# Residual and output gate moved into the PSUM sums of the expert stage, with another routing and loading order

## What was changed

`gate2` is multiplied onto the rows of each turn (VectorE, before the rows are split into a high and a low part) and onto the shared expert's down weights (GpSimd, which then also makes their low part). `x` is added to the PSUM banks by four products with the identity in the second Q turn. After the last turn, one multiplication by `final_g` per half is left; ScalarE takes the squares of the banks themselves. In routing, the steps of the two token blocks are interleaved, the counting products stand between the products of the shared expert, and the shared expert's down products move behind the first turn's gate and up products. SyncE waits for the shared down products only ahead of the second pair's down weights, issues the third pair's gate and up ahead of those, and issues the loads of a Q turn alternately. The test for rows past capacity is read in turn 4.

```diff
 N_QUAD = KINDS.count("Q")
+X_TURN = KINDS.index("Q", KINDS.index("Q") + 1)
 TURN_OF = [t for t, (_, places, _, _, _) in enumerate(TURNS) for _ in range(len(places) // 2)]
+
+
+def load_order():
+
+    loads = []
+    for kind, places, load, _, _ in TURNS[1:]:
+        loads += [("gate_up", load, None), ("down", load, 0)]
+        if kind == "Q":
+            loads.append(("gate_up", load + 1, None))
+        loads.append(("down", load, 1))
+        if kind == "Q":
+            loads += [("down", load + 1, 0), ("down", load + 1, 1)]
+    second = loads.index(("gate_up", 2, None))
+    loads.insert(1, loads.pop(second))
...
             sp.wait_ge(M.lo_g, 2 * G_SH + 2)
             load_gate_up(0, (0, 1))
             sp.wait_ge(M.lo_d, D_SH + 1)
-            load_pair_down(0, (0, 1))
+            for j in range(2):
+                load_down_of(0, j, j)
             sp.wait_ge(M.used_g, 2 * G_SH + 2)
-            sp.wait_ge(M.used_d, D_SH + 2)
             sp.wait_ge(ordered, 1)
-            for _, places, load, _, _ in TURNS[1:]:
-                ids = [sp.value_load(order_i[0:1, i:i + 1], min_val=0, max_val=E - 1) for i in places]
-                for k in range(len(places) // 2):
-                    load_gate_up(load + k, ids[2 * k:2 * k + 2])
-                for k in range(len(places) // 2):
-                    load_pair_down(load + k, ids[2 * k:2 * k + 2])
+            ids = {}
+            for what, load, j in LOADS:
+                if load not in ids:
+                    places = TURNS[TURN_OF[load]][1]
+                    part = places[:2] if load == TURNS[TURN_OF[load]][2] else places[2:]
+                    ids[load] = [sp.value_load(order_i[0:1, i:i + 1], min_val=0, max_val=E - 1) for i in part]
+                if what == "gate_up":
+                    load_gate_up(load, ids[load])
+                else:
+                    if load == 1:
+                        sp.wait_ge(M.used_d, D_SH + 2)
+                    load_down_of(load, j, ids[load][j])
+                if load == 7 and j == 1:
+                    past_sp = rows_past(sp)
...
             block_roots(1)
+            pool.wait_ge(M.landed_d[D_SH % 2], 16)
+            pool.wait_ge(in_["mods"], 512)
+            shared_d = raw_d[:, D_SH % 2, :].rearrange("p (c n) -> p c n", c=2)
+            link(pool.tensor_tensor(shared_d, shared_d, gate2.unsqueeze(1).to_broadcast([P, 2, D]), ALU.mult))
+            shared_scaled = steps[0]
+            pool.wait_ge(M.hi_d, D_SH + 1)
+            pool.tensor_tensor(d_lo[:, :], raw_d[:, D_SH % 2, :], d_hi[:, :].bitcast(F32), ALU.subtract).then_inc(M.lo_d, 1)
             double_roots()
...
-                        act.wait_ge(y_ps, 4 * s + 2 * m + 2)
-                        act.activation(y_hi[:, m * 512:(m + 1) * 512], bank(5 + m), ACT.Copy).then_inc(y_a, 1)
+                        act.wait_ge(y_g, 2 * s + m + 1)
+                        act.activation(y_hi[:, cols(m)], y_gated[:, cols(m)], ACT.Copy).then_inc(y_a, 1)
 
                 def body(s):
...
+            hi_down(D_SH)
             act.wait_ge(rt_ps, 1)
             act.activation(score_t, bank(7)[0:E, 0:T], ACT.Sigmoid).then_inc(rt_sc, 1)
-            hi_down(D_SH)
-            act.wait_ge(M.used_g, 2 * G_SH + 2)
             for b in range(TB):
-                act.activation(silu[:, b, :], bank(4 + b)[:, 0:FF], ACT.Silu).then_inc(M.silu_done, 1)
+                act.wait_ge(h_ready, 4 + b + 1)
+                act.activation(tok[0][:, b, :, :], h_chunks[:, b, :, :], ACT.Copy).then_inc(tok_hi, 1)
             sparse_phase()
 
...
-            if_over(act, over)
+            with act.If(past_act > 0):
+                over()
             split_hi(G_FF1, 0, True)
-            split_hi(G_FF1, 1, True)
             for b in range(TB):
                 for m in range(2):
-                    for j, t in enumerate((x, h)):
-                        act.wait_ge(x_ready, 2 + 4 * b + 2 * m + j + 1)
-                        square_half(2, 4 * b + 2 * m + j, t[:, b, cols(m)], 52 + 4 * b + 2 * m + j)
-            transposed(3)
+                    if b == 0:
+                        act.wait_ge(half_sum, m + 1)
+                    else:
+                        act.wait_ge(summed, N_TURN)
...
                 def rows_down(s):
 
                     for m in range(2):
+                        dve.wait_ge(y_ps, 4 * s + 2 * m + 2)
+                        dve.tensor_tensor(y_gated[:, cols(m)], bank(5 + m), gate2[:, cols(m)], ALU.mult).then_inc(y_g, 1)
                         dve.wait_ge(y_a, 2 * s + m + 1)
-                        hi, lo = (t[:, m * 512:(m + 1) * 512] for t in (y_hi, y_lo))
-                        dve.tensor_tensor(lo, bank(5 + m), hi.bitcast(F32), ALU.subtract).then_inc(y_v, 1)
+                        dve.tensor_tensor(y_lo[:, cols(m)], y_gated[:, cols(m)], y_hi[:, cols(m)].bitcast(F32), ALU.subtract)\
+                            .then_inc(y_v, 1)
...
+            for step in (choice, tops, group_sums, group_max, group_taken, group_in, group_penalty, masked_choice, expert_max,
+                         expert_taken, expert_in, taken_scores, score_sum, score_inverse):
+                both(step)
+            weights(0)
+            weights(1).then_inc(rt_sel, 1)
...
-            by_place = bank(4)[:, 0:P].rearrange("p (b e) -> p b e", b=TB)
+            dve.tensor_scalar(order_i[:, :], bank(7)[0:1, P:P + E], -1.0, None, ALU.add).then_inc(ordered, 1)
+            by_place = bank(7)[:, 0:P].rearrange("p (b e) -> p b e", b=TB)
             link(dve.tensor_copy(row_of[:, :, :], by_place))
             pick_rows(0)
-            tok_rest(1).then_inc(tok_lo, 1)
+            tok_rest(1, 1).then_inc(tok_lo, 1)
+            gate(M, 0, 0)
             sparse_phase()
 
...
+            with dve.If(past_dve > 0):
+                over()
 
             dve.wait_ge(in_["gains"], 80)
-            for b in range(TB):
+            def final_part(b):
+
                 for m in range(2):
-                    n = cols(m)
-                    if (b, m) == (0, 0):
-                        dve.wait_ge(half_sum, 1)
-                        dve.wait_ge(y_v, 2 * N_TURN)
-                    elif (b, m) == (0, 1):
-                        dve.wait_ge(half_sum, 2)
-                    else:
-                        dve.wait_ge(summed, N_TURN)
-                    link(dve.tensor_tensor(pending[:, b, n], bank(2 * b + m), gate2[:, n], ALU.mult))
-                    dve.tensor_tensor(x[:, b, n], x[:, b, n], pending[:, b, n], ALU.add).then_inc(x_ready, 1)
-                    dve.wait_ge(x_ready, 2 + 4 * b + 2 * m + 1)
-                    if (b, m) == (0, 0):
-                        dve.wait_ge(summed, N_TURN)
-                    dve.tensor_tensor(h[:, b, n], x[:, b, n], final_g[:, n], ALU.mult).then_inc(x_ready, 1)
+                    dve.wait_ge(ss_a, SUMS[2] + 4 * b + m + 1)
+                    dve.tensor_tensor(x[:, b, cols(m)], bank(2 * b + m), final_g[:, cols(m)], ALU.mult).then_inc(x_ready, 1)
 
             def normed(k, b, gain):
 
...
@@ -1756,7 +1852,8 @@
             def twice_normed(b):
 
                 roots(2, b)
-                scaled(h[:, b, :], h[:, b, :], 2 + b, pre1).then_inc(h_ready, 1)
+                dve.wait_ge(summed, N_TURN)
+                scaled(h[:, b, :], x[:, b, :], 2 + b, pre1).then_inc(h_ready, 1)
 
             def add_normed(k, base, gain, factor):
...
+            final_part(0)
+            split_lo(G_FF1, 0, True)
             twice_normed(0)
-            split_lo(G_FF1, 0, True)
-            transposed(3, qs=(0,))
+            final_part(1)
+            transposed(3, qs=(0, 1))
             twice_normed(1)
-            transposed(3, qs=(1, 2, 3))
+            transposed(3, qs=(2, 3))
             split_lo(G_FF1, 1, True)
...
+                            pe.wait_ge(xg_rest, 2)
                     if s:
                         pe.wait_ge(sp_gate, s)
+                    if s == X_TURN:
+                        for b in range(TB):
+                            for m in range(2):
+                                pe.matmul(bank(2 * b + m), ident, x[:, b, cols(m)], start=False, stop=False, skip_group_check=True)
                     rows_gate_up(s)
+                    if s == 0:
+                        pe.wait_ge(M.at_lo, D_SH + 1)
+                        pick_t(0)
+                        for b in range(TB):
+                            down(M, D_SH, b)
...
                     if more:
                         fill(2 * s + 4)
+                    if s == N_TURN - 1:
+                        pe.wait_ge(y_v, 2 * s)
+                        rows_t(s)
                     if s:
                         scatter(s - 1)
                     if s + 1 < N_TURN:
                         pick_t(s + 1)
-                    rows_t(s)
+                        rows_t(s)
                     if more:
...
-            gate_up(M, G_SH, 0, 0)
-            gate_up(M, G_SH, 0, 1)
-            pe.wait_ge(rt_sel, 1)
```

(118 more changed lines are left out.)

187 lines of the change are left out of this document (104 added, 83 removed).

## What the kernel has to compute

```python
x = x + gate1[:, None, :] * (merged @ w_out[l])
h2 = modulate(rms_norm(x, norm2_g[l]), shift2, scale2)
y = moe_ffn(h2.reshape(b * s, d), w_router[l], router_bias[l], w_gate_e[l], w_up_e[l],
            w_down_e[l], w_gate_sh[l], w_up_sh[l], w_down_sh[l]).reshape(b, s, d)
x = x + gate2[:, None, :] * y
return rms_norm(x, final_g)
...
scores = jax.nn.sigmoid((xt @ w_router).astype(jnp.float32))
choice = scores + router_bias.astype(jnp.float32)
grp_score = jnp.sum(lax.top_k(grp, 2)[0], axis=-1)
_, gidx = lax.top_k(grp_score, TOPK_GROUPS)
_, eidx = lax.top_k(jnp.where(emask, choice, NEG), TOPK_EXPERTS)
...
ye = swiglu(xt[rows], w_gate_e[e], w_up_e[e], w_down_e[e]) * wr[:, None]
acc.at[rows].add(ye.astype(acc.dtype))
...
return routed + swiglu(xt, w_gate_sh, w_up_sh, w_down_sh)
```

## Baseline

| what | before |
|---|---|
| median of 3 runs | 1350.91 us |
| the profiled execution, its own time | 1351.17 us |
| its span in the trace | 1349.4 us |
| TensorE matmuls busy | 1214.6 us (90%) |
| VectorE busy | 554.2 us (41%) |
| ScalarE busy | 452.0 us (33%) |
| GpSimd busy | 45.6 us (3%) |
| mean granted TensorE clock | 0.954 |
| moved in slices 10 to 21 of 40 (33.7 us each), counted from 0 | 376 to 422 GB/s |
| moved in slices 24 to 28 | 187 to 198 GB/s |

### Profiler output for the unedited kernel

The page is one execution under the profiler, slowest core; times in us unless marked ns, Lnnn a source line. Parts: engine busy times, 40 slices in busy tenths (PEclk is TensorE's granted clock), DMA queues, the critical chain, the costliest instruction groups (busy, mean ns, idle before and its releaser), DMA issues.

```text
span 1349.4 us, 16311 instructions
## 1 busy us (share of the span) xinstructions
PE 1214.6 (90%) x6501; PEld 841.4 (62%) x6504; DVE 554.2 (41%) x805; ACT 452.0 (33%) x657; POOL 45.6 (3%) x66
## 2 busy tenths in 40 slices
PE   3799999879799789969999869999989988899998
PEld 0677677765344335424554328888879866688886
DVE  0545545674111112211121146464456654544444
ACT  1345445242111112201222134444445544444443
POOL 1000000000000000000000020020010001000000
PEclk9799999979899889979999979999999978899999
DMA  9986565548999999999999996555525106355540
GB/s 345 374 292 241 217 222 185 209 165 331 376 422 420 393 422 421 421 387 422 421 421 421 417 331 196 187 187 187 198 100 187 63 1 210 122 199 189 187 152 32
DMA packets 115087, 360.03 MB, mean 267 GB/s; under 512 B 14995, under 2 KB 62404, under 8 KB 83980
## 3 DMA queue, kind: packets, MB, share of 16 engines
q1 hardware_dynamic: 113360, 352.71, 69.1%
q10 hardware_dynamic: 1340, 2.94, 0.6%
q0 software_dynamic: 320, 3.46, 0.6%
HBM read 355.89 MB, written 4.50 MB: 267 GB/s over the span
## 4 chain that ended last, share of the span: by engine, by line
PE 80%; DMA 9%; DVE 5%; ACT 3%; issue 1%; POOL 1%; SPq 1%; ACTq 0%; DVEq 0%; POOLq 0%
PE bank L1943 30%; PE bank L2120 16%; PE bank L2047 9%; DMA ring<-in_w_up_e 6%; PE bank L2145 5%; PE bank L1994 5%; PE bank L2097 3%; PE bank L2157 3%; DMA att<-in_buckets 1%; PE bank L2212 1%; DMA raw_g<-in_w_in 1%; PE bank L1959 1%; PE bank L2234 1%; DVE g_lo L1243 1%; PE bank L2036 1%
## 5 line engine op out<-in xcount | busy, mean ns | idle before, releaser
L1243 DVE TENSOR_TENSOR g_lo<-raw_g,g_hi 128x2048 fp32r<-128x2048 f32 (+2 forms) x88 | 201.8, 2295 | 119.1 <-ACT g_hi L798 62.4
L2120 PE MATMUL bank<-ring,xg 128*64 128x512 f32 (+1 forms) x1152 | 211.9, 636 | 41.6 <-DMA ring<-in_w_up_e 41.6
L1943 PE MATMUL bank<-g_hi,xt_hi 128*128 128x512 f32 (+1 forms) x592 | 240.1, 406 | 5.8 <-DVE xt_lo L1859 2.2
L1943 PE MATMUL bank<-g_hi,xt_lo 128*128 128x512 f32 (+1 forms) x592 | 232.7, 393 | 0.0
L1943 PE MATMUL bank<-g_lo,xt_hi 128*128 128x512 f32 (+1 forms) x592 | 232.4, 392 | 0.0
L2120 PEld LDWEIGHTS bank<-ring,xg 128*64 128x64 f32 (+1 forms) x1152 | 65.6, 133 | 184.5 <-issue 184.5
L1943 PEld LDWEIGHTS bank<-g_hi,xt_hi 128*128 128x128 f32 x592 | 113.0, 191 | 35.7 <-issue 10.2
L1943 PEld LDWEIGHTS bank<-g_hi,xt_lo 128*128 128x128 f32 x592 | 112.6, 190 | 24.1
L1943 PEld LDWEIGHTS bank<-g_lo,xt_hi 128*128 128x128 f32 x592 | 112.9, 191 | 21.2
L2145 PE MATMUL bank<-ring,a_t 128*64 128x512 f32 (+1 forms) x576 | 102.2, 597 | 1.4 <-DVE pickT L1346 0.9
L1388 DVE SCALAR_TENSOR_TENSOR arena<-arena,w_row_of,bank 128x256 f32<-128x256 f32 x28 | 13.5, 481 | 218.4 <-ACT arena L918 214.3
(11 more groups left out here) (347 smaller groups left out, 1579.9 us busy)
## 6 DMA issues: line engine op xcount, KB each, us to landing
ring<-in_w_gate_e SPq DMA_DIRECT2D x64, 1024.0 KB, 12.5
ring<-in_w_up_e SPq DMA_DIRECT2D x64, 1024.0 KB, 16.5
ring<-in_w_down_e SPq DMA_DIRECT2D x64, 1024.0 KB, 15.5
raw_g<-in_ffn_w_gu SPq DMA_DIRECT2D x44, 1024.0 KB, 8.5
raw_g<-in_w_in SPq DMA_DIRECT2D x26, 1024.0 KB, 7.0
raw_d<-in_ffn_w_down SPq DMA_DIRECT2D x22, 1024.0 KB, 4.9
ada_d<-in_w_ada SPq DMA_DIRECT2D x16, 1024.0 KB, 5.0
raw_g<-in_w_out SPq DMA_DIRECT2D x8, 1024.0 KB, 5.1
```

The lines of the kernel that those rows point to most:

```text
L1243: dve.tensor_tensor(lo, raw, hi.bitcast(F32), ALU.subtract).then_inc(S.lo_g, 1)
L1943: last = pe.matmul(out_, src[s][:, c, b * P:(b + 1) * P], w((g_hi, g_lo)[m], i), start=start and i == 0 and k == 0, stop=stop and i == len ...
L2120: last = pe.matmul(bank(4)[r, :].rearrange("p (g n) -> p g n", g=2), xg[:, s // 2 % 2, c, at_:at_ + r.stop - r.start], gate_up_raw(pair, j ...
```

## Timing with the edit

New time over old: 1.0126, so slower.

The changed kernel takes 1369.07 us, the median of 4 runs (1367.36 to 1369.6), against 1350.53 us of 4 runs of the kernel before: the ratio is 1.0126, 95% interval 1.0104 to 1.0148. By this ratio it is some 17 us slower, by the two medians 18.5 us, where 9.5 us less had been forecast. The profiled execution has a span of 1367.2 us, 17.8 us more than before.

What follows compares the result with a forecast made beforehand. The prediction took the expert stage to be paced by transfers, at about 420 GB/s in most slices. Start 4 to 5 us, Q turns about 3 and end 2 made about 9.5 us won: 1341.5 us, range 1334.5 to 1347.

Steps and rivals of the forecast that it cites:

- The start of the weight stream: Start of expert stage: second pair's load issued near 304 us, 7 us earlier; 4 to 5 us counted as won.
- The premise behind that step: Expert stage: transfers set the pace, so time is won where the stream of expert weights starts earlier or has fewer holes.
- The rival named for the slower side: Routing: sigmoid waits behind GpSimd's slow scaling, routing 8 us later, other gains 2 us: 1357 us; slower overall given 0.05.
- TensorE's products before its second turn: Early expert stage: same products to do, gate and up ending perhaps 2 us earlier than 336.5 us, limiting the start's gain.
- Alternating the loads of a Q turn: Q turns: queues get a down matrix while gate and up wait for their slot; closing holes worth about 3 us.
- The end of the expert stage: After the last turn: one weight split moves behind the squares (1.9 us), gating and adding go; normed rows 2 us earlier.
- The extra VectorE work of each turn and the four identity products: Expert turns: this added work falls into waits for transfers; no cost counted for it.

## Looking back

### Why the prediction was wrong

The forecast was 1341.5 us, the measured time is 1369.07 us. The kernel got slower for two reasons that weigh about the same, and both were in the change. First, routing became longer: the order of the experts, which SyncE needs before it can load their weights, came 41.3 us after the second norm's first VectorE step instead of 33.2 us, above all because GpSimd's new work on the shared weights blocked VectorE. Second, in a Q turn (four experts, two pairs of weights) the alternated loads made TensorE wait longer and left the transfers empty: from the fourth pair's load to the next layer's first load it took 455.4 us instead of 449.6 us. With only the load order put back the kernel took 1363.6 us (1.0091 times the kernel before); with GpSimd's work moved aside and the sigmoid ahead of the weight split, 1365.6 us (1.0094); with both, 1356.2 us (1.0024), against 1.0126 for the change as it is.

- The start of the weight stream. The weights are loaded in pairs of experts, and the second pair's load is the first that needs the order. "[...] the routing chain is shorter; I estimate the issue near 304, 7 us earlier." This step failed: the load was issued at 316.8 us, 5.6 us later than before. The interleaving saved time on VectorE. From its first routing step to the last weights it was 8.2 us before (288.3 to 296.5) and 8.6 us after (293.4 to 301.9), 2.3 us of which were one stalled sum; with the two causes removed it was 6.3 us. What was left out of the prediction's sum is that GpSimd's passes block VectorE. The 4.5 us scaling of the shared weights made a VectorE step of 1.28 us take 5.52 us; the 4.6 us pass for the low part made a sum of 0.17 us take 2.5 us. With GpSimd aside the order came 8.6 us earlier after the norm.
 The Trainium skill, page SBUF — State Buffer, section Who interferes with whom, says that a VectorE instruction with two inputs in SBUF, the memory on the chip, contends with a GpSimd instruction that reads SBUF, that this contention is an exclusive lock, and that a VectorE instruction with at most one SBUF input, outside its two-port modes, doesn't contend. The traces agree: the steps with two SBUF inputs were held to the end of the pass (the sum ended at 297.5 us, the pass at 297.4 us), and 16 MAX8 steps with one input took 1.19 us beside the same pass, as long as with GpSimd aside (1.19 us).
- The premise behind that step, that an earlier start of the weight stream wins time, did not come out either. With both causes removed the second pair's load came 32.4 us after the norm's first step, against 37.3 us before the change, and the kernel was still not faster (1.0024): the fourth pair's load, which waits for the second turn's products, came 65.3 us after that step against 62.8 us. Most of the earlier start came from moving the shared expert's down products out of routing: with these back in their old place, and the steps still interleaved, the load came 36.3 us and the order 34.5 us after the norm's first step, against 37.3 and 33.2 us before the change.
- The rival named for the slower side, the sigmoid waiting behind GpSimd's scaling and the routing 8 us later, had the right place and size and the wrong cause; that its 8 us meet the measured 8.1 us is luck. The scaling had ended at 279.9 us and delayed the sigmoid by holding VectorE's norm step. ScalarE's split of the shared weights, put ahead of the sigmoid, waited until 290.7 us for TensorE to clear the sum banks (4.0 us idle, released by that matmul), and TensorE then stood still for 2.3 us until the sigmoid was done. The rival's 1357 us were 12 us short; it had nothing for the loads.
- Not foreseen: the idle TensorE lost its clock. It waited 2.3 us for the sigmoid and 3.0 us for the routing weights, and from 303 to 313 us the granted clock was 0.51, the lower of its two levels (1.2 and 2.4 GHz), against 1.00 in the same stretch before. 18 products of the shared expert took 7.9 us (2.86 and 5.02), which go at 0.23 us each, 4.1 us, at the full clock. With GpSimd aside the clock was 1.00 from 301 to 312 us.
- TensorE's products before its second turn were to end some 2 us earlier, and the start to bring 4 to 5 us in all. They ended 11 us later, from the same causes and from the 5.6 us of shared down products that now stand between the first two turns. With those products put back too, on top of the other three edits, the fourth pair's load came 2.7 us earlier after the norm in the trace, with no measurable time won (1.0033 against 1.0024).
- Alternating the loads of a Q turn was to close holes in the transfers, worth about 3 us. This step failed in its sign. Queue time was taken as free to rearrange. But in a Q turn TensorE waits for the second pair's gate and up weights, and what is put ahead of them delays them: in the second Q turn they landed 16.0 us after their issue instead of 12.9 us, with a 1 MB down matrix in front that takes some 2.5 us at 420 GB/s (an estimate). What is no longer behind them is missing while TensorE works: the transfers fell to between 0 and 131 GB/s for four slices of 1.5 us, where with the old order two slices showed 262 and 333 GB/s. Over the whole kernel TensorE's waits for these weights came to 43.0 us, with the old order to 38.0 us.
- The end of the expert stage was to bring 2 us. Up to the next layer's first product 1.2 us were won, and to the end of the span nothing: from that layer's first load it is 563.1 us before and 564.0 us after. Where the 1.2 us went stays open. GpSimd's small sum behind the squares took 1.95 us, against some 0.2 us for its neighbours, while VectorE made a weight split of 2.3 us that had been moved ahead. It ended when the split did (818.0 us). That looks like the same exclusion the other way round; no run tested it.
- The extra VectorE work of each turn and the four identity products were to fall into waits for transfers. This held: in P turns (two experts) the gate loads of the changed kernel follow each other every 15.0 to 15.3 us, as before, though VectorE is busy 32 us more; and with the old load order, GpSimd aside and the shared products back, the stage from the fourth pair's load to the next layer's took 449.7 us, against 449.6 us before the change.

What is open: the last 0.2 to 0.3%. A part may be GpSimd's pass: moved ahead of the norm it made TensorE wait 3.0 to 3.2 us for a VectorE split in three of the four traces (2.0 us in the other). Without the pass, which leaves the shared expert's weights without their gate, the kernel took 1352.9 us (1.0015, interval 1.0000 to 1.0030), 1.6 us less, within the noise. That the two main causes enlarge each other (0.67% added, 1.02% together) isn't shown: in the traces, from the norm to the next layer's first load, they are worth 7.6 and 7.5 us alone and 14.8 us together. A scaling of the shared weights on VectorE, in a gap, wasn't tried.

### What to carry to other kernels

Work moved to an idle GpSimd was not free here while VectorE was on the critical path: look for the VectorE steps with two SBUF inputs in the stretch where the GpSimd pass will run, and add what is left of the pass to them. Before work is spent on starting a stream earlier, look at what releases its later transfers: here the fourth load waited for TensorE's products, and an earlier second load won no time that could be measured. In a stream of transfers, put first what the waiting engine needs next and keep enough behind it to last through that engine's work; a hole in the transfers is not closed by moving into it what used to fill the next one. A wait ahead of a small step on a shared engine (here a weight split ahead of a sigmoid) is paid by everything behind it, and an idle TensorE pays a second time with its clock.

### What was not expected of the hardware

A GpSimd pass held a VectorE step with two SBUF inputs until the pass ended: a 4.5 us pass cost 4.2 us on a step of 1.3 us, a 4.6 us pass 4.1 us on a weight split of 2.3 us, and without the pass the split took 2.3 us again. It seems to work both ways: a GpSimd sum of one column took 1.95 us beside a VectorE split, and 2.12 us beside one in the kernel before, against 0.19 us alone. The granted TensorE clock fell to 0.51 after waits of 2.3 and 3.0 us with 5.5 us of dense products between them, and stayed there for some 9 us of dense products.
